# Gated expert outputs summed by an accumulating scatter into one DRAM row per token

### Which function is being tuned?

```python
def moe(h, router_w, router_b, w_up, b_up, w_down, b_down):
    logits = (xt @ router_w + router_b).astype(jnp.float32)
    top_vals, top_idx = lax.top_k(logits, TOP_K)
    gates = jax.nn.softmax(top_vals, axis=-1)
    ...
    def expert_block(args):
        e, xb = args
        hu = xb @ w_up[e] + b_up[e]
        g = jnp.minimum(hu[:, :D_FF], SWIGLU_LIMIT)
        lin = jnp.clip(hu[:, D_FF:], -SWIGLU_LIMIT, SWIGLU_LIMIT)
        glu = g * jax.nn.sigmoid(SWIGLU_ALPHA * g)
        return ((lin + 1.0) * glu) @ w_down[e] + b_down[e]

    y_rows = lax.map(expert_block, (blk_expert, x_rows)).reshape(n_rows, d)
    y = jax.ops.segment_sum(y_rows * row_gate[:, None].astype(y_rows.dtype), row_tok, num_segments=t + 1)[:t]
```

### Which lines change?

The tensor of four rows per token becomes one of one row per token and 128 spare rows (ysd). Before the first expert TensorE makes each token's gated sum of biases, ScalarE copies it out, and GpSimd writes it to the 512 rows. The tables now carry the gate beside the token; a row without a token has gate 0 and goes to a spare row of its own. ScalarE scales by the gate as it copies an expert's output, and the scatter adds to the row in DRAM instead of writing it, with all 128 rows of the tile. At the end 4 tiles of 128 rows are read back and turned; nothing is weighted there.

```diff
@@ -274,7 +274,7 @@
     h2d = nc.dram_tensor("h2d", [S, D], F32, kind="Internal").ap()
-    yrd = nc.dram_tensor("yrd", [4 * S, D], F32, kind="Internal").ap()
+    ysd = nc.dram_tensor("ysd", [S + 128, D], F32, kind="Internal").ap()
...
@@ -1161,7 +1160,7 @@
     sg_, sl_, ss_ = ms[2:4], ms[4:6], [C("dwa", 0, 512), rstd]
-    vq, vq2 = ms[4], ms[5]
+    bias = [(og[:, 0:512], og[:, 512:1024]), (ac[:, 0:512], ac[:, 512:1024]), (ms[2][:, :], ms[3][:, :]), (ms[4][:, :], ms[5][:, :])]
     pu, pd, pm = Ring(banks[0:4]), Ring(banks[4:6]), Ring(banks[6:8])
@@ -1238,6 +1237,7 @@
             e.wait_ge(*on("m.bias"))
+            e.wait_ge(*on("m.gb", 2 * NB - 1))
         bs = []
@@ -1320,6 +1320,13 @@
         pe_tables(e, range(8))
+        e.wait_ge(*on("bdn"))
+        e.wait_ge(*on("m.gmT"))
+        for n in range(2 * NB):
+            blk, hf = divmod(n, 2)
+            if n >= 4:
+                e.wait_ge(*on("m.gb", n - 4))
+            mm(e, banks[n % 4][:, :], gmT[:, blk_(blk)], bdn[:, 512 * hf:512 * hf + 512], True, True).then_inc(up("m.gbp", n), 1)
         pe_turn_x(e, 0)
@@ -1334,15 +1341,11 @@
-        e.wait_ge(*on("bdn"))
-        e.wait_ge(*on("m.gmT"))
         e.wait_ge(*on("m.oA", NE - 1))
-        for f in range(8):
-            mm(e, banks[f][:, :], bdn[:, blk_(f)], gmT[:, :], True, False)
         for blk in range(NB):
-            e.wait_ge(*on("m.ys", 3 * blk + 2))
+            e.wait_ge(*on(f"yl{blk}"))
             for f in range(8):
-                ins = mm(e, banks[f][:, blk_(blk)], ysum[blk][:, blk_(f)], ident, False, blk == NB - 1)
+                ins = e.transpose(banks[f][:, blk_(blk)], ysum[blk][:, blk_(f)], ident)
                 if blk == NB - 1:
@@ -1438,9 +1441,14 @@
         act(e, gmT[:, :], pm.at(("m.gm",))[0:32, :], ACT.Copy).then_inc(up("m.gmT"), 1)
-        act_turn_x(e, 0)
         for p in range(3):
             act_piece(e, p)
+        for n in range(2 * NB):
+            blk, hf = divmod(n, 2)
+            e.wait_ge(*on("h2d"))
+            e.wait_ge(*on("m.gbp", n))
+            act(e, bias[blk][hf], banks[n % 4][:, :], ACT.Copy).then_inc(up("m.gb", n), 1)
+        act_turn_x(e, 0)
         for n in range(NE):
@@ -1461,19 +1469,13 @@
         act_overflow(e)
-        e.wait_ge(*on("og", NE - 1))
-        for blk in range(NB):
-            e.wait_ge(*on(f"yl{blk}a", blk))
-            act(e, ysum[blk][:, :], yl[blk][:, 0:D], ACT.Copy, scale=gt[:, blk, 0:1]).then_inc(up("m.y0", blk), 1)
-
     def act_down(e, n):
...
             act_piece(e, down_at(n) + pc + 3)
-        if n:
-            e.wait_ge(*on("og", n - 1))
+        e.wait_ge(*on(*(("og", n - 1) if n else ("m.gbd", 0))))
         e.wait_ge(*on("m.pc", down_at(n) + 3))
         for c in range(2):
-            ins = act(e, og[:, 512 * c:512 * c + 512], pd.at((f"o{c}", n))[:, :], ACT.Copy)
+            ins = act(e, og[:, 512 * c:512 * c + 512], pd.at((f"o{c}", n))[:, :], ACT.Copy, scale=gsl[:, n:n + 1])
         ins.then_inc(up("m.oA", n), 1)
...
@@ -1533,9 +1535,14 @@
         bv = pm.at(("tab", ns[0]))[:, 0:2 * len(ns)].rearrange("p (e a) -> p e a", a=2)
+        at, past = iv[:, ns[0]:ns[-1] + 1, :], st[:, 8:8 + len(ns)]
+        e.wait_ge(*v.last())
         e.wait_ge(*on("m.tab", ns[-1]))
-        e.tensor_copy(iv[:, ns[0]:ns[-1] + 1, 0], bv[:, :, 0]).then_inc(v.up(), 1)
-        ts(e, iv[:, ns[0]:ns[-1] + 1, 1], bv[:, :, 1], 4096.0, ALU.add).then_inc(up("m.idx", ns[-1]), 1)
+        ts(e, past, bv[:, :, 1], 0.0, ALU.is_le, nort[:, 0:1], ALU.mult).then_inc(v.up(), 1)
+        e.tensor_copy(at[:, :, 0], bv[:, :, 0]).then_inc(v.up(), 1)
+        e.tensor_copy(gsl[:, ns[0]:ns[-1] + 1], bv[:, :, 1]).then_inc(v.up(), 1)
+        e.wait_ge(*v.last())
+        tt(e, at[:, :, 1], bv[:, :, 0], past, ALU.add).then_inc(up("m.idx", ns[-1]), 1)
@@ -1572,26 +1579,17 @@
         e.tensor_copy(cnt[:, :], b[:, 128:160]).then_inc(up("m.cnt"), 1)
-        qv = vq[:, 0:128].rearrange("p (n e) -> p n e", n=NB)
-        q2v = vq2[:, 0:128].rearrange("p (n e) -> p n e", n=NB)
-        ts(e, qv, oh[:, :, 2, :], 2.0, ALU.mult).then_inc(v.up(), 1)
-        e.wait_ge(*v.last())
-        tt(e, qv, qv, oh[:, :, 1, :], ALU.add).then_inc(v.up(), 1)
-        ts(e, q2v, oh[:, :, 3, :], 3.0, ALU.mult).then_inc(v.up(), 1)
-        e.wait_ge(*v.last())
-        tt(e, qv, qv, q2v, ALU.add).then_inc(v.up(), 1)
-        for blk in range(NB):
-            tk = C("tok", blk, blk + 1)
-            ts(e, vals[:, blk, :, 0], io32, 0.0, ALU.mult, tk, ALU.add).then_inc(v.up(), 1)
-            ts(e, vq[:, 256 + blk:257 + blk], tk, 4.0, ALU.mult, -4096.0, ALU.add).then_inc(v.up(), 1)
-            e.wait_ge(*v.last())
-            ts(e, vals[:, blk, :, 1], qv[:, blk, :], vq[:, 256 + blk:257 + blk], ALU.add).then_inc(v.up(), 1)
+        e.tensor_copy(vals[:, :, :, 0], bc(C("tok"), NB, 32)).then_inc(v.up(), 1)
+        ts(e, nort[:, :], C("tok", 3, 4), 128.0, ALU.add).then_inc(v.up(), 1)
         for blk in range(NB):
...
                     up("m.gm") if blk == 3 and j == 3 else v.up(), 1)
+        e.wait_ge(*on("m.gm"))
+        e.tensor_copy(vals[:, :, :, 1], gm[:, :, :]).then_inc(v.up(), 1)
+        e.wait_ge(*v.last())
         for n in range(8):
@@ -1687,8 +1685,7 @@
                 dve_piece(e, up_at(n) + pc + 3)
-            if n:
-                e.wait_ge(*on("m.hT", 2 * n - 1))
+            e.wait_ge(*on(*(("m.hT", 2 * n - 1) if n else ("m.gbd", 0))))
             dve_hidden(e, n, [pu.at(("up", 4 * n + q)) for q in range(4)], up_at(n) + 7, "m.", v)
@@ -1700,15 +1697,6 @@
         dve_overflow(e)
-        for blk in range(NB):
-            e.wait_ge(*on("m.y0", blk))
-            for j in range(1, 4):
-                if j == 2:
-                    e.wait_ge(*on(f"yl{blk}b", blk))
-                if j > 1:
-                    e.wait_ge(*on("m.ys", 3 * blk + j - 2))
-                stt(e, ysum[blk][:, :], yl[blk][:, D * j:D * j + D], gt[:, blk, j:j + 1], ysum[blk][:, :], ALU.mult,
-                    ALU.add).then_inc(up("m.ys", 3 * blk + j - 1), 1)
         for f in range(8):
@@ -1746,8 +1734,11 @@
                 e.wait_ge(*on("o.tab", ob))
+                ts(e, st[:, 8:9], banks[6][:, 1:2], 0.0, ALU.is_le, nort[:, 0:1], ALU.mult).then_inc(ov.up(), 1)
                 e.tensor_copy(idxo[:, 0:1], banks[6][:, 0:1]).then_inc(ov.up(), 1)
-                ts(e, idxo[:, 1:2], banks[6][:, 1:2], 4096.0, ALU.add).then_inc(up("o.idx", ob), 1)
+                e.tensor_copy(gsl[:, NE:NE + 1], banks[6][:, 1:2]).then_inc(ov.up(), 1)
+                e.wait_ge(*ov.last())
+                tt(e, idxo[:, 1:2], banks[6][:, 0:1], st[:, 8:9], ALU.add).then_inc(up("o.idx", ob), 1)
                 ts(e, selb[:, 32:33], C("pmod")[0:96, :], ovl[0:96, ob:ob + 1], ALU.is_equal).then_inc(up("o.sel", ob), 1)
...
@@ -1780,8 +1771,8 @@
             e.wait_ge(*on(*x))
-        e.indirect_dma_start(yrd, bass.IndirectOffsetOnAxis(ap=col, axis=0), og[:, :], None, bounds_check=4 * S - 1,
-                             oob_is_err=False).then_inc(up(*done, by=16), 16)
+        e.indirect_dma_start(ysd, bass.IndirectOffsetOnAxis(ap=col, axis=0), og[:, :], None,
+                             compute_op=ALU.add).then_inc(up(*done, by=16), 16)
@@ -1804,6 +1795,12 @@
         pool_gather(e, 1)
+        for n in range(2 * NB):
+            blk, hf = divmod(n, 2)
+            e.wait_ge(*on("m.gb", n))
+            e.dma_start(ysd[blk_(blk), 512 * hf:512 * hf + 512], bias[blk][hf]).then_inc(
+                up("m.gbd", n - 2 * NB + 1, by=16), 16)
+        e.wait_ge(*on("m.gbd", 0))
         for n in range(NE):
@@ -1815,11 +1812,8 @@
         e.wait_ge(*on("m.pc", NP - 1))
-        yd = yrd.rearrange("(n p j) d -> n p (j d)", p=128, j=4)
         for blk in range(NB):
-            for hf, half in enumerate("ab"):
-                e.dma_start(yl[blk][:, 2 * D * hf:2 * D * hf + 2 * D], yd[blk, :, 2 * D * hf:2 * D * hf + 2 * D]).then_inc(
-                    up(f"yl{blk}{half}", blk, by=16), 16)
+            e.dma_start(ysum[blk][:, :], ysd[blk_(blk), :]).then_inc(up(f"yl{blk}", by=16), 16)
```

More of the change, by code:

```diff
@@ L49 @@
     "pe.now_and_then": (
-        "a.lg", "a.gate", "a.kt", "a.kv", "a.yt", "a.out", "m.lg", "m.pos", "m.gmt", "m.row", "m.cb",
+        "a.lg", "a.gate", "a.kt", "a.kv", "a.yt", "a.out", "m.lg", "m.pos", "m.gmt", "m.row", "m.cb", "m.gbp",
         "l.cm", "l.czt", "l.ck", "l.ct", "l.cvm", "l.cp", "l.cpt", "l.cpv", "l.nqt", "l.kt", "l.put",
@@ L56 @@
         "a.lexp", "a.lsqrt", "a.gsig", "a.dgx", "a.dl", "a.ckk", "a.cv", "a.glow", "a.crs", "a.gabs",
-        "a.gln", "a.qexp", "a.kexp", "a.eb", "a.hroot", "m.rowA", "m.y0", "m.gexp", "m.gmT", "l.nqk", "l.nqs",
+        "a.gln", "a.qexp", "a.kexp", "a.eb", "a.hroot", "m.rowA", "m.gb", "m.gexp", "m.gmT", "l.nqk", "l.nqs",
         "l.nqq", "l.cmp", "l.kvk", "l.kvv", "l.kwk", "l.kwv", "l.kwg", "l.kT", "l.cxA", "l.cmq", "l.czs",
@@ L1130, in program @@
     gm = sb("gm", [128, NB, 32], stack=arena)
+    gsl = sb("gsl", [128, NE + 1], stack=arena)
```

(8 more changed lines are left out.)

### What did one profiled run look like?

The page is one execution under the profiler, slowest core; times in us unless marked ns, Lnnn a source line. Parts: engine busy times, 40 slices in busy tenths (PEclk is TensorE's granted clock), DMA queues, the critical chain, the costliest instruction groups (busy, mean ns, idle before and its releaser), DMA issues.

```text
span 3305.1 us, 34598 instructions
## 1 busy us (share of the span) xinstructions
PE 2940.3 (89%) x13127; PEld 2209.2 (67%) x13127; DVE 2074.5 (63%) x2916; ACT 1459.2 (44%) x1836; POOL 796.6 (24%) x267
## 2 busy tenths in 40 slices
PE   3996888599999999999999776978899989799998
PEld 1445664578777777877777555756676767566776
DVE  4236642679999899999888654465445335644443
ACT  1134231267776766677667432343333233323331
POOL 0202500144454455445454210000000200000002
PEclk7996559599999999999999878978999999789999
DMA  6222201278988888888989644111110321210111
GB/s 234 77 90 77 77 26 71 83 297 362 366 344 347 358 339 324 354 356 349 361 354 364 253 179 154 65 52 51 52 52 26 124 83 63 77 44 34 52 51 51
DMA packets 105630, 584.34 MB, mean 177 GB/s; under 512 B 7825, under 2 KB 19089, under 8 KB 78449
## 3 DMA queue, kind: packets, MB, share of 16 engines
q1 hardware_dynamic: 91952, 531.91, 41.5%
q0 software_dynamic: 11888, 41.30, 3.4%
q10 hardware_dynamic: 1616, 8.82, 0.7%
HBM read 565.23 MB, written 25.69 MB: 179 GB/s over the span
## 4 chain that ended last, share of the span: by engine, by line
PE 51%; DVE 27%; DMA 9%; issue 7%; ACT 5%; POOL 0%; ACTq 0%; DVEq 0%; SPq 0%; POOLq 0%
PE ps L149 49%; DVE t_wl L153 12%; DMA t_w<-in_exp_w_down 7%; DVE t_ms L157 2%; ACT t_wh L169 2%; DVE t_xt L153 2%; PE ps L2074 1%; DVE t_a L161 1%; DVE t_ac L153 1%; DVE t_s L2673 1%; DMA t_yl<-yrd 1%; ACT t_s L169 1%; ACT L169 1%; DVE t_ms L161 1%; ACT t_a L169 1%
## 5 line engine op out<-in xcount | busy, mean ns | idle before, releaser
L149 PE MATMUL ps<-t_wh,t_xt 128*128 128x512 f32 x3168 | 1027.7, 401 | 30.5 <-DVE t_wl L153 21.0
L169 ACT ACTIVATE t_wh<-t_w 128x2048 fp32r<-128x2048 f32 x396 | 748.5, 1919 | 317.0 <-PE ps L149 124.8
L153 DVE TENSOR_TENSOR t_wl<-t_w,t_wh 128x2048 fp32r<-128x2048 f32 x330 | 781.8, 2420 | 123.9 <-ACT t_wh L169 123.6
L149 PEld LDWEIGHTS ps<-t_wh,t_xt 128*128 128x128 f32 x3168 | 601.3, 190 | 190.8 <-DVE t_wl L153 37.8
L149 PE MATMUL ps<-t_wl,t_xt 128*128 128x512 f32 x1584 | 628.5, 397 | 0.0
L153 POOL TENSOR_TENSOR t_wl<-t_w,t_wh 128x2048 fp32r<-128x2048 f32 x66 | 349.8, 5300 | 383.1 <-ACT t_wh L169 383.1
L149 PE MATMUL ps<-t_hh,t_ph 128*128 128x512 f32 x800 | 330.4, 413 | 28.7 <-DVE t_hl L153 22.5
L149 PEld LDWEIGHTS ps<-t_wl,t_xt 128*128 128x128 f32 x1584 | 300.7, 190 | 71.0
L153 POOL TENSOR_TENSOR t_pl<-t_w,t_ph 128x1024 fp32r<-128x1024 f32 (+1 forms) x32 | 75.9, 2373 | 1128.1 <-ACT t_ph L169 1128.1
L149 PE MATMUL ps<-t_hl,t_ph 128*128 128x512 f32 x800 | 322.1, 403 | 0.0
L149 PE MATMUL ps<-t_hh,t_pl 128*128 128x512 f32 x800 | 321.6, 402 | 0.0
(11 more groups left out here) (377 smaller groups left out, 4045.2 us busy)
## 6 DMA issues: line engine op xcount, KB each, us to landing
t_w<-in_exp_w_up SPq DMA_DIRECT2D x132, 2048.0 KB, 8.4
t_w<-in_exp_w_down SPq DMA_DIRECT2D x66, 2048.0 KB, 9.2
t_w<-in_w_in SPq DMA_DIRECT2D x27, 2048.0 KB, 7.7
t_w<-in_ada_w SPq DMA_DIRECT2D x12, 2048.0 KB, 8.0
t_w<-in_w_out SPq DMA_DIRECT2D x6, 2048.0 KB, 7.6
t_yl<-yrd POOLq DMA_DIRECT2D x8, 1024.0 KB, 16.0
t_w<-in_cmp_w SPq DMA_DIRECT2D x4, 2048.0 KB, 7.8
xd<-t_xT ACTq DMA_DIRECT2D x2, 2048.0 KB, 6.6
```

The source lines that it names most:

```text
L149: return e.matmul(out, lhsT, rhs, start=start, stop=stop, skip_group_check=True)
L153: return e.tensor_tensor(out, a, b, op)
L169: return e.activation(out, a, f, bias=bias, scale=scale, accum_out=acc)
```

### How fast was the old version?

| | us |
|---|---|
| median of 3 runs | 3308.01 |
| lowest, highest | 3302.04, 3313.21 |
| profiled execution, its own time | 3306.96 |
| its span in the profile | 3305.1 |
| TensorE busy | 2940.3 (89%) |
| VectorE busy | 2074.5 (63%) |
| ScalarE busy | 1459.2 (44%) |
| GpSimd busy | 796.6 (24%) |
| DMA queue 1 (weights), share of 16 engines | 41.5% |
| DMA queue 0 (from GpSimd), share of 16 engines | 3.4% |

### Faster or slower?

The kernel needs nearly the same time, 0.47% more.

The change took 3321.79 us (median of 7 runs, 3320.14 to 3324.94) against 3304.84 us for the kernel before on the same chips (3301.62 to 3313.21). The ratio is 1.0047, with a 95% interval of 1.0035 to 1.0059: slower by about half a per cent.

A forecast was written before the change was run, and what follows sets the result against it. In the expert stage it saw little to spare: TensorE busy 201.2 of 205.0 us, DMA engines 0.90. Terms: -17 + 5 + 8 + 3 = -1 us, so near 3307; likeliest 3306 us, range 3286 to 3342.

The forecast's parts named there:

- The end of the experts: Between the last expert's read-backs and the end of xT: four 512 KB tiles, no weighted sums, about 17 us less.
- The open waits for the scatters: After the last expert's and the overflow block's adding scatters: 2 to 3 us more each, 5 us in sum.
- The start: Before the first expert: bias matmuls fill TensorE's 18.7 us idle time, no more than a microsecond either way.
- The step that failed: In each expert: 1.9 us more DMA engine time, mostly absorbed, so 0.25 us per expert, 8 us.
- free tenth: In the expert stage: the DMA engines' share beyond 0.90 busy, which should absorb most of the 1.9 us per expert.
- strongest way to a loss: In some 24 experts the extra 1.9 us all lands in the w_down load: +45 us, not +8, about 3344 us.
- the 8 forecast: In the expert stage: 0.25 us per expert for the added scatter traffic, 8 us.
- The tables: Longer index conversions for the tables: 3 us more.
- Rows without a token: In each expert's scatter: half the rows were dropped before; now 512 KB written and 512 KB read, about 0.77 MB more.

### Why was the prediction wrong?

**The outcome.** The kernel became slower by 17 us (3304.8 to 3321.8). The main cause is that the scatter adds, beside the weight loads that the experts wait for. With the same kernel, the same 128 rows and only the adding taken out, the time was 3291.1 us, 30.7 us less: 23.9 us in the stage of the experts (from the first expert's first product to the issue of the 32nd scatter), and 2.8 and 2.6 us in the two waits behind it that stand open for a scatter. Without the adding, which the sums need, the rest of the change is a gain of about 14 us (3304.8 - 3291.1).

**The end of the experts.** The prediction took 17 us off between the read-backs and the next layer, because four 512 KB tiles come back and not 8 MB, and no weighted sums follow. The direction was right and the size too small: from GpSimd's memset behind the last scatter to the end of xT it was 39.2 us before and 16.7 after, 22.5 less. The last tile landed 9.7 us after the first read-back was issued (2003.5 - 1993.8), where about 13 had been assumed. Some of it came back at once: the 2 KB load of the positions behind it held VectorE up for 5.0 us and not 2.3. The likely reason, which no run tests, is that it now comes closer behind the three w_in loads: before they were issued by 1987.2 us and it at 1999.1, now they are issued from 1996.6 and it at 2009.7.

**The open waits for the scatters.** The prediction added 2 to 3 us each for the last expert's and for the overflow block's scatter. That was right. From the issue of the last expert's scatter to the VectorE instruction that waits for it 6.4 us passed, 3.4 before; from the issue of the overflow block's scatter to the memset behind it 6.0, 2.6 before. With the 128 rows written and not added they were 3.6 and 3.4 us.

**The start.** The prediction gave the bias products, which move ahead of the first expert, no more than a microsecond either way. The start became 2.0 us shorter: the products lie in TensorE's wait for the first gather, ScalarE rounds the first weight pieces before the gather lands and not after it, and sixteen small VectorE operations in the router gave way to three. What each of these is worth was not measured.

**The step that failed.** It is the overlap that the prediction assumed in the stage of the experts. It reckoned the additional traffic at 1.9 us of the DMA engines per expert. That is what the share of queue 0 gives (2.5 us per scatter with adding and 128 rows, against 0.6 for writing with the empty rows dropped). Then it said that most of this "should slip into the free tenth" of the DMA engines, and put 0.25 us per expert on the clock. The runs showed 25.6 us in 32 experts, 0.8 us each: two fifths of the engines' time came through. ScalarE waited 49.3 us longer for the loads of w_down, and TensorE, at the end of that chain, was idle for 22.1 us longer. A free share of 0.10 is a mean over a window of 205 us. In all but the last experts the scatter leaves 3 to 6 us before the first of the two w_down loads that ScalarE and, behind it, VectorE wait for. Its last packets land about 17 us after its issue, so both loads run beside it, and they land 10.3 us after their issue in place of 9.2. That the place is what lets so much through is argued and not shown, for no run moved the scatter. The prediction had named this load and this collision, and had priced it fully in 24 experts as its strongest way to a loss, +45 us; the truth lay between the two. The other errors offset each other in part: the end gave 5.5 us more than reckoned and the tables cost 3 us less, which hid some of the 17.6 us that the experts cost beyond the 8 forecast.

**The tables.** The prediction added 3 us for longer index conversions. With writing and dropped rows, and all the rest of the change in place, the stage took 1240.8 us against 1241.2 before, so they cost nothing that could be seen.

**Rows without a token.** The prediction priced all added bytes alike, those of the rows without a token (about half of the 128) and those that adding moves. They do not cost alike. Writing 128 rows in place of about 64 cost the stage 2.0 us; adding in place of writing cost 20.1 us with the empty rows dropped and 23.9 with all of them. In the 20.1, 8.7 us are busy time of TensorE at a granted clock of 0.98 in place of 0.99, and 11.4 its idle time; in the 23.9, 18.3 are idle time. Dropping the empty rows from the adding scatter, which keeps the sums whole, brought the kernel from 3321.8 to 3310.7 us, which is still slower than before.

**GpSimd.** Its scatter instruction became longer (4.9 to 5.9 us on average), which looks like a cause. It is none: with the adding instruction issued for every expert and nearly all rows dropped, its median was 6.1 us against 6.2 with the change, GpSimd was busier than with the change and the stage took 1238.1 us, 3.1 less than before.

**What stays open.** The switch is shown, the way in which adding delays the loads only in part. With each tile written twice and nothing added, the scatters' packets took the engines as long as the adding ones, and ScalarE waited as long for w_down: 148.5 us, 148.9 with the change, 114.7 with the tile written once. So plain traffic can delay this load as much; but that kernel's stage was longer still, 1280.1 us, and GpSimd was busy for 184 us more of it, so its total does not speak for the traffic alone. With each tile written once and as many rows gathered, the stage was 1265.8 us, close to the change's 1266.7, but the wait for w_down rose to 127.0 us only. Against a rule that the engines' time alone sets the cost stands this pair: adding about 64 rows and writing 128 take the engines the same time by the queue's share, and their stages were 1260.9 and 1242.8 us. A part of that gap, 10.6 us, is busy time of TensorE at a slightly lower granted clock, and no run tells whether that comes from the adding. Whether an adding scatter costs more because its packets stay in flight for longer was not tried, nor was a scatter that leaves at another point of the expert.

The Trainium skill, in "DMA: Bandwidth & Descriptors", section "Rules for kernel authors", says that an accumulating transfer reads its destination and writes it later. The runs agree with the read as far as time can show it: a scatter's packets took the engines 2.5 us when adding and 1.2 when writing the same 128 rows. No run here shows the order.

### What carries over to other kernels?

An adding transfer is to be priced as a read and a write of its destination, and at the stage in which it runs, not at the one that it relieves: here its packets held the engines for twice as long as a write's, and 22.5 us were gained at the end and 25.6 lost in the experts. A mean spare share of the DMA engines does not say that a transfer fits into it: here the scatter was in flight beside the load that the chain waits for, and two fifths of its added engine time came through. To judge such a change, turn the operation and the number of rows on and off apart from each other: here the rows alone cost the stage 2 us and the adding 20 to 24. And compare what waits for what, not only the totals: a kernel made to imitate the change reached the same stage time with a third of the added wait for the load.

### What did the runs show of the hardware?

- An adding scatter of 128 rows of 4 KB took the 16 DMA engines about 2.5 us, a writing one 1.2; with about 64 rows it was 1.3 and 0.6 (from queue 0's share of the span, within 0.1 us).
- From the issue of the overflow block's scatter to the memset behind it, 6.0 us passed when adding 128 rows, 4.0 when adding only those with a token, 3.4 and 2.6 when writing them. From the issue of the last expert's scatter to the instruction that waits for it, dropping rows saved nothing: 6.4 us when adding 128 rows, 6.7 when adding those with a token, 3.6 and 3.4 when writing them.
- The shortest indirect scatter instruction on GpSimd took 1556 ns with adding, also when nearly all rows were dropped, and 961 to 982 ns without.
- The bytes that the profile counts for an adding scatter are those of its source alone: queue 0 moved 46.01 MB both when adding and when writing 128 rows, while its share was 5.0% and 3.7%. So GB/s does not show what adding costs the engines, and the DMA share does.
